# Order of work inside the steps of two attentions that are interleaved with a projection

### What does this kernel compute?

```python
(qa, ka, va, qb, kb, vb, qc, kc, vc, qi, ki, wi, gates) = split(xn @ w_in[l])
# a: 8 heads of 64
sc = einsum('bqhd,bkhd->bhqk', qn, kn) * scale + bias
p  = masked_softmax(sc, valid);  o_a = einsum('bhqk,bkhd->bqhd', p, vn)
# c: 8 heads of 64, keys limited to the 256 best of an index score
score = einsum('bqhs,bqh->bqs', relu(qi . ki), wi);  vals, idx = top_k(score, 256)
sc = einsum('bqhd,bqkhd->bhqk', qn, k[idx]) * scale
p  = masked_softmax(sc, valid);  o_c = einsum('bhqk,bqkhd->bqhd', p, v[idx])
```

### What was edited?

In both stages, and on three engines, the order inside a step is changed; no instruction is added or taken away. On TensorE the transposes of item s-1 follow the scores of item s directly, and both parts of the projection stand between the transposes and the product with the values; before, one part stood ahead of the transposes and the rest behind them. On ScalarE the copy of the transposes and the exponentials come first, and the evictions of the projection and the rounding of weights behind them. On VectorE the normalising comes ahead of the subtraction of the weight split.

```diff
@@ second_pe (the same in third_pe)
                 att["scores_pe"](s)
-                for part in fill[s][:1]:
-                    qk_pe(part)
                 att["trans_pe"](s)
-                for part in fill[s][1:]:
+                for part in fill[s]:
                     qk_pe(part)
                 att["pv_pe"](s)
@@ second_act (the same in third_act)
             for s in range(att["steps"]):
-                for part in fill[s][:1]:
-                    qk_act(part)
                 att["pt_act"](s)
                 att["exp_act"](s)
-                for part in fill[s][1:]:
+                for part in fill[s]:
                     qk_act(part)
                 att["o_act"](s)
@@ second_dve
                 att["max_dve"](s)
                 for qt, r in rounds[s][:1]:
                     topk_dve(l, qt, r)
+                att["norm_dve"](s)
                 for part in fill[s]:
                     qk_dve(part)
-                att["norm_dve"](s)
                 for qt, r in rounds[s][1:]:
                     topk_dve(l, qt, r)
```

### Where does the old version spend its time?

One profiled execution on the slowest core, in us unless ns is written; L12 is line 12 of the kernel. 1 busy time (PEld: TensorE's weight loads), 2 busy tenths in 40 slices (PEclk: granted clock), 3 DMA queues, 4 the chain that ended last, 5 costly groups with the idle time before them and its releaser, 6 DMA issues.

```text
span 3931.6 us, 48734 instructions
## 1 busy us (share of the span) xinstructions
PE 3754.8 (96%) x19696; PEld 2926.1 (74%) x19696; DVE 2064.6 (53%) x3222; ACT 1441.7 (37%) x2374; POOL 86.9 (2%) x135
## 2 busy tenths in 40 slices
PE   7998999999989899999999999999999999999999
PEld 6776888888855557887666677688876666877887
DVE  4553454455543326556886544634478765355444
ACT  4322332222344424334244453522234445443222
POOL 0000000000000000000010000000010000000000
PEclk9999999999999999999999999999999999999999
DMA  6321434233210012332322133233332222323331
GB/s 211 102 76 54 147 105 129 92 113 102 71 44 20 25 57 78 99 98 92 109 89 75 38 98 100 70 107 97 92 111 78 76 65 75 108 75 89 98 98 59
DMA packets 395692, 346.16 MB, mean 88 GB/s; under 512 B 12048, under 2 KB 357648, under 8 KB 395344
## 3 DMA queue, kind: packets, MB, share of 16 engines
q1 hardware_dynamic: 388512, 321.71, 26.9%
q0 software_dynamic: 6960, 21.34, 1.9%
HBM read 330.96 MB, written 2.10 MB: 85 GB/s over the span
## 4 chain that ended last, share of the span: by engine, by line
PE 77%; DVE 10%; ACT 5%; issue 2%; POOL 0%; ACTq 0%; DVEq 0%
PE ps L456 49%; PE ps L467 5%; PE ps L469 4%; PE ps L468 4%; DVE WL L418 2%; ACT WH L410 1%; PE ps L2529 1%; PE ps L2507 1%; PE ps L2116 1%; PE ps L2129 1%; DVE arena_m L2774 1%; PE ps L689 1%; PE ps L3212 1%; PE ps L3213 1%; PE ps L3214 1%
## 5 line engine op out<-in xcount | busy, mean ns | idle before, releaser
L418 DVE TENSOR_TENSOR WL<-ring,WH 128x2048 fp32r<-128x2048 f32 (+4 forms) x245 | 498.2, 2033 | 357.2 <-ACT WH L410 356.7
L410 ACT CAST WH<-ring 128x2048 fp32r<-128x2048 f32 (+4 forms) x245 | 415.5, 1696 | 434.1 <-PE ps L456 319.0
L456 PE MATMUL ps<-MH,WH 128*128 128x512 f32 x976 | 381.5, 391 | 10.4 <-DVE WL L418 10.4
L456 PE MATMUL ps<-ML,WH 128*128 128x512 f32 x976 | 381.1, 390 | 0.0
L456 PE MATMUL ps<-MH,WL 128*128 128x512 f32 x976 | 381.1, 390 | 0.0
L456 PE MATMUL ps<-IH,WH 128*128 128x512 f32 (+1 forms) x892 | 330.5, 371 | 7.6 <-DVE modv L838 3.2
L456 PE MATMUL ps<-IL,WH 128*128 128x512 f32 (+1 forms) x892 | 327.0, 367 | 0.0
L456 PE MATMUL ps<-IH,WL 128*128 128x512 f32 (+1 forms) x892 | 326.3, 366 | 0.0
L467 PE MATMUL ps<-MH,WH 128*128 128x512 f32 x768 | 322.2, 420 | 0.0
L469 PE MATMUL ps<-MH,WL 128*128 128x512 f32 x768 | 302.2, 393 | 0.0
L468 PE MATMUL ps<-ML,WH 128*128 128x512 f32 x768 | 300.9, 392 | 0.0
(11 more groups left out here) (350 smaller groups left out, 6936.2 us busy)
## 6 DMA issues: line engine op xcount, KB each, us to landing
ring<-in_w_in SPq DMA_DIRECT2D x62, 1024.0 KB, 5.1
ring<-in_w_ada SPq DMA_DIRECT2D x48, 1024.0 KB, 8.0
ring<-in_ffn_w_up SPq DMA_DIRECT2D x88, 512.0 KB, 5.1
ring<-in_w_gu SPq DMA_DIRECT2D x88, 512.0 KB, 5.1
ring<-in_ffn_w_down SPq DMA_DIRECT2D x28, 768.0 KB, 4.7
ring<-in_w_down SPq DMA_DIRECT2D x28, 768.0 KB, 4.4
ring<-in_gla_w_in SPq DMA_DIRECT2D x24, 512.0 KB, 4.1
arena_m<-arena_m POOLq DMA_DIRECT2D x72, 128.0 KB, 2.9
```

The lines of the kernel that those rows point to most:

```text
L410: nc.scalar.copy(split_slot(key, WH), raw_slot(key)).then_inc(act_done, mark("act", ("rounded", k)))
L418: nc.vector.tensor_tensor(split_slot(key, WL), raw_slot(key), split_slot(key, WH).bitcast(F32), ALU.subtract).then_inc(dve_done, mark("dve ...
L456: m = nc.tensor.matmul(out, l, r, start=(i == 0), stop=(i == len(pairs) - 1))
```

### How long did it take before?

| | before |
|---|---|
| time, median of 3 runs | 3934.48 us (3934.47 to 3935.56) |
| span of the profiled execution | 3931.6 us |
| PE busy | 3754.8 us (96%) |
| DVE busy | 2064.6 us (53%) |
| ACT busy | 1441.7 us (37%) |
| chain that ended last | PE 77%, DVE 10%, ACT 5%, issue 2% |

### What was predicted before the run?

TensorE sets the end in both stages; its three waits, about 46 us over two layers, are the most the change can return. 55 us lost against 40 to 46 recovered, about 11 us slower: 3945 us, range 3922 to 3966 us.

### Did it help?

Change in run time: +0.42%.

| | before | after |
|---|---|---|
| time, median | 3935.02 us (3934.47 to 3937.04, beside the changed kernel) | 3951.26 us (3950.17 to 3958.72) |
| ratio | | 1.0042, 95% interval 1.0029 to 1.0054 |
| span of the profiled execution | 3931.6 us | 3947.9 us |

The changed kernel is 16.2 us slower, 0.42%. These lines of the page after answer to the table of before: no instruction came or went, and PE's busy time is even a little lower, so what was added is idle time. On the chain that ended last 77% by PE became 72%, and DVE rose from 10% to 12%.

A forecast was written before the change was run, and what follows sets the result against it.

The forecast's parts named there:

- Cover lost at the transposes: TensorE reaches the transposes early and waits: 21 us for 16 items with 512 keys, 10 us for 32 shorter items.
- Recovered by covering the copy of the transposes: Before the product with the values, two projection parts instead of one cover the copy: some 20 us recovered.
- Recovered by scaling ahead of the split: Before the transposes, the split of 2.28 us no longer stands ahead of the normalising: perhaps 20 us recovered.
- lost again by the split ahead of the next maximum: On VectorE, waiting for ScalarE's rounding and then subtracting delays the next maximum: about 2 us on 12 splits, 24 us lost.
- The way to the other side: If splits fall into slack behind short items and only cover for the copies counts, the 24 us vanish: about 3922 us.

### Why was the prediction right, and which of its terms were not?

The main cause of the 16 us is the order on TensorE: the projection part that ran between the scores and the transposes was time in which the probabilities could be finished, and without it TensorE comes to the transposes early and waits: their waits grew from 11.2 to 31.4 us in the first layer, though part of that is the running out of the scores, which the projection part had borne before. With that order alone put back in the changed kernel, 11 of the 16 us went (ratio to the kernel before 1.0013). With the evictions on ScalarE put back as well, the time was that of the kernel before (1.0003); but the clock was granted a little more, and executions of equal mean clock were still some 6 us longer, which points to the moved weight split (rounding on ScalarE, subtraction on VectorE). So the order is some 9 to 11 of the 16 us (9 by executions with a mean clock of 0.992, of 3947.9 to 3950.4 us with the whole change and 3939.4 to 3942.0 us with the order put back), and the rest is, as far as is known, mostly the split. The new order of TensorE and the later evictions, without the move of the split, cost even 27 us (1.0067); of that about 16 us are withheld clock, by an estimate from the mean clocks of 0.987 and 0.991.

The prediction forecast 11 us slower, 3945 us with a range from 3922 to 3966 us; 3951.3 us came. It named the right mechanisms, lost cover and a split that makes the next item late. That it came within 6 us is partly luck: two of its terms were too large by some 15 us each, on opposite sides.

- *Cover lost at the transposes, 31 us (1.3 us behind each of 16 items with 512 keys, 0.3 us behind each of the 32 with 256 and 384).* With only 64 columns of each piece of weights rounded and subtracted, in both kernels, the changed one was 13 us slower; that is this term, less some 4 us that covering the copies gave, and with up to 5 us of granted clock in it. There an item with 512 keys waits 0.71 us, about 0.6 us more than the tail of the short scores ahead of it, and the first item of the first stage 1.77 us against 0.36 us. Nearly all items with 256 and 384 keys wait only for the tail of the scores, 0.55 and 0.76 us, which the kernel before paid too, at the projection part. The estimate took the whole part of 1.3 us as needed cover, while in the trace of before the part started at 1993.15 us and the probabilities were ready at 1994.01 us: by these rows an item could lose 0.9 us at most.
- *Recovered by covering the copy of the transposes, about 20 us.* This step failed. Of the 16 waits before the product with the values that had been put down to the copy in a layer, only one per stage, of 1.4 us, was a wait for it. The others are 0.36 us, and they are there however early the copy ends. In the changed kernel one copy ended 1.9 us ahead, and the load came 0.35 us late all the same (timeline of the changed kernel):

```profile
2004.61 0.58 ACT L2180 COPY arena_m<-ps 128x512 f32<-128x512 f32 x1
...
2007.09 0.42 PEld L2129 LDWEIGHTS ps<-arena_m 128*64 128x64 f32 x8 [0.35 <-issue]
```

  The gain was one wait per stage, 1.0 us each, about 4 us in all. The releaser named beside a short wait had been taken for its cause.
- *Recovered by scaling ahead of the split, 20 us, and lost again by the split ahead of the next maximum, 24 us.* The forecast was a net loss of 4 us. With the splits cut to 64 columns of each piece the kernel before gained 25 us and the changed one 30 us, so they cost about 5 us more where they now stand, with an uncertainty of about 9 us from the intervals of the three ratios. The size of the net fits, its parts were not measured, and the count was off: 12 splits were priced, three per stage, while the trace has four per stage in the loops. The wait at the transposes went from items 0, 4, 9 and 13 to items 1, 5, 10 and 14. Where the cover is kept the move changes no time (1.0003; some 6 us of waiting, paid by the clock): the transposes' waits sink from 11.2 to 8.7 us, and the scores' waits for their banks rise from 1.6 to 10.1 us in the first layer.
- *The way to the other side, 3922 us, if the splits fell into slack.* They did not: VectorE was busy for 92.8 of the 110 us from 1950 us on, the first stage of the kernel before, and a split that stands behind one item's scaling is ahead of the next item's maximum.

The fixed waits fit a rule of the Trainium skill, page "TensorEngine Tiling (Array Packing)", section "Key Properties": changing the tiling mode, not just the tile, drains TensorE. The trace agrees: the scores use 64 rows of the array, the transposes and the projection all 128 and the values 64 columns. The full-array load behind scores with 256 to 512 keys comes 0.33 to 0.76 us late and the values' load 0.35 us, with the data ready; behind scores with 128 keys it is about 0.1 us. At a granted clock of 0.50 the values' load of item 4 came 0.65 us late in the kernel before, so this time goes with TensorE's clock and not with ScalarE's copy. No run here took the change of mode away, so that it is the drain is the page's word, and the late loads are the trace's.

### What carries over to other kernels?

Work that stands between a producer and its consumer on the busiest engine is cover; before moving it, measure how late the consumer's data would be, and look at the items that have no slack. In an in-order engine a long side job moved behind one item's last operation stands ahead of the next item's first: here the wait moved on by one item. A wait that has the same size for every item of a shape, whatever was ready when, isn't a wait for the releaser named beside it, and here no order that kept the neighbouring shapes gave it back.

### What did the runs show of the hardware?

TensorE's clock fell behind waits of some 2 to 4 us. In the kernel before, the wait of 2.45 us before item 4 of the first stage was followed by 0.50 granted (1.2 of 2.4 GHz) in three slices and by 0.90 in a fourth (slices of 1 us, kernel before):

```profile
1977.00:1978.00 1.00, 0.00 (x0) 0.00 (x0) 1.00 (x2) 0.00 (x0) 0.00 (x0) 1.00 0.00 0
1978.00:1979.00 1.00, 0.28 (x2) 0.28 (x3) 0.96 (x5) 0.00 (x0) 0.00 (x0) 0.89 0.00 0
1979.00:1980.00 1.00, 1.00 (x4) 0.85 (x3) 0.97 (x4) 0.37 (x1) 0.00 (x0) 0.50 0.74 113
...
1981.00:1982.00 1.00, 1.00 (x5) 0.35 (x5) 0.97 (x2) 0.53 (x3) 0.00 (x0) 0.50 1.08 386
1982.00:1983.00 1.00, 1.00 (x8) 0.47 (x8) 0.96 (x4) 0.77 (x4) 0.00 (x0) 0.90 0.60 211
```

Such a fall withholds about 1.7 us in the sum over its slices. Not every wait of that length brings one: the kernel before also waited 2.42 us before item 0, the changed kernel 2.98 us before item 10, and the clock stayed at 1.00. A shorter one can: in the changed kernel it fell behind the 1.77 us before item 0, with a wait of 1.23 us before the scores just ahead. The changed kernel has about as many falls as the kernel before (5.1 against 6.8 us withheld), so they are no part of its loss. They are more than half of the loss, by that estimate, when TensorE's order and the evictions were changed without the split: waits of up to 4.0 us there, 23.9 us withheld, and a kernel some 10 us slower than with the whole change (1.0067 against 1.0042). And they can hide a loss: with the split moved alone the time stayed the same (1.0003), while executions of equal mean clock were some 6 us longer.
